# One fp32r mask product per bank and interleaved score products in three attentions of a two-block transformer step

### What does this kernel compute?

```python
# differential attention, per block of 128 queries
s = jnp.einsum('bhmqd,bhmkd->bhmqk', qblk, kh).astype(jnp.float32) * scale
p = jax.nn.softmax(jnp.where(mask, s, -jnp.inf), axis=-1)
a = p[:, :, 0] - lam * p[:, :, 1]
o = jnp.einsum('bhqk,bhkd->bhqd', a.astype(vh.dtype), vh)
of = of * lax.rsqrt(jnp.mean(of * of, axis=-1, keepdims=True) + RMS_EPS)
of = of * subln_g.astype(jnp.float32) * (1.0 - lambda_init)
return o @ w_o
...
# stick-breaking attention
z = jnp.einsum('bhqd,bhkd->bhqk', qblk, k_sb).astype(jnp.float32) * scale
log_one_minus = jnp.where(mask, jax.nn.log_sigmoid(-z), 0.0)
tail = lax.cumsum(log_one_minus, axis=3, reverse=True) - log_one_minus
a = jnp.where(mask, jnp.exp(jax.nn.log_sigmoid(z) + tail), 0.0)
...
# sliding-window attention
s = jnp.where(valid[None, :, None, None], s, MASK_VALUE)
p = jax.nn.softmax(jnp.concatenate([s, sink], axis=-1), axis=-1)[..., :-1]
```

### What does the change do?

The mask (-1e30 where a key is hidden) and the identity are also kept rounded to fp32r. One fp32r product per bank writes the mask over all 512 columns, with the mask repeated by a broadcast, and it now comes first; the score products accumulate on top. Score products alternate between channels 0 to 63 and channels 64 to 127, each into a bank of its own; in the stick-breaking and the sliding-window attention two groups are therefore issued at a time. In the differential attention, the rotated keys are transposed after value pieces 2 and 3, and the scores of groups 0 to 4 lie after value pieces 3 to 7, those of group 5 right behind them. Weights have a buffer for each group. Transposition and weighing follow after the value pieces with a pipeline of two steps, and the norm of the first 128 queries is taken while the second 128 are still being weighed. The first three output pieces are multiplied for one block of queries and then for the other.

```diff
     t.chan = sb(ctx, "chan", [P, N_CH])
...
         d.cos, d.sin, d.mask = sb(c, "cos", [P, 128]), sb(c, "sin", [P, 128]), sb(c, "diff_mask", [P, 512])
...
         d.sq = [sb(c, f"df_sq{i}", [P, HALF]) for i in range(2)]
         d.ss = sb(c, "df_ss", [P, TB * DIFF_HEADS])
...
         d.close = close_tiles(c, "00")
     t.peer = []
...
+    def rows_block(self, n, tb, banks, xh, xl, first, final):
+
+        e, bank = self.e, self.t.bank
+        hi, lo = self.t.hi[n % SPLIT], self.t.lo[n % SPLIT]
...
@@ -568,12 +579,21 @@
     def close_first(self, tag):
         self.turn_split(tag, self.t.resid, lambda tb: self.s.norm_v(("x", tag, tb)))
 
-    def scores(self, bank, n, tb, heads, q_of, k_of, mask):
-        e = self.e
-        for i, h in enumerate(heads):
-            out = bank[:, i * n:(i + 1) * n]
-            e.matmul(out, q_of(h)[..., tb * P:(tb + 1) * P], k_of(h)[..., 0:n], start=True, stop=False)
-            last = e.matmul(out, self.t.ident, mask[:, tb * SEQ:tb * SEQ + n], start=False, stop=True)
+    def masks(self, banks, n, tb, mask):
+
+        c = HALF // n
+        for bank in banks:
+            self.e.matmul(bank[:, :].rearrange("p (c k) -> p c k", c=c), self.t.ident_r[:, :],
+                          bcast(mask[:, tb * SEQ:tb * SEQ + n], 1, c), start=True, stop=False)
+
+    def score_pairs(self, banks, groups, q_of, k_of):
+
+        tb, n, heads = groups[0]
+        for i in range(len(heads)):
+            for w in range(2):
+                h = groups[w][2][i]
+                last = self.e.matmul(banks[w][:, i * n:(i + 1) * n], q_of(h)[..., tb * P:(tb + 1) * P],
+                                     k_of(h)[..., 0:n], start=False, stop=i == len(heads) - 1)
         return last
...
+    def diff_scores(self, g):
+        e, s, t, d = self.e, self.s, self.t, self.t.diff
+        tb, n, heads = DIFF_GROUPS[g]
+        e.wait_ge(*s.turned_copy(("df_kt", min(g, 1), 1)))
+        if g >= 2:
+            e.wait_ge(*s.heads_s(("df_exp", g - 2)))
+        banks = [t.bank[4 + 2 * (g % 2) + m] for m in range(2)]
+        self.masks(banks, n, tb, d.mask_r)
+        for i, h in enumerate(heads):
+            for m in range(2):
+                r = slice(m * HD, (m + 1) * HD)
+                last = e.matmul(banks[m][:, i * n:(i + 1) * n], d.qt[r, h, tb * P:(tb + 1) * P], d.kt[r, h, 0:n],
+                                start=False, stop=i == len(heads) - 1)
+        last.then_inc(s.heads_t.tick(("df_scores", g)), 1)
+
     def diff(self):
...
         for j in range(KT):
...
-            self.rows(begin["diff", "k"] + j, (4, 5, 2, 3), xh[:, j, :], xl[:, j, :], j == 0, j == KT - 1)
+            self.rows(begin["diff", "k"] + j, (4, 5, 6, 7), xh[:, j, :], xl[:, j, :], j == 0, j == KT - 1)
...
-            self.rows(begin["diff", "v"] + j, (4, 5, 6, 7), xh[:, j, :], xl[:, j, :], j == 0, j == KT - 1)
...
+                self.turn_split("df_qt", d.q, lambda tb: s.heads_v(("df_rot_q", tb)))
+        e.wait_ge(*s.turned_copy(("df_qt", 1, 1)))
+        e.wait_ge(*s.heads_s(("df_mask",)))
+        for j in range(KT):
+            self.rows(begin["diff", "v"] + j, (0, 1, 2, 3), xh[:, j, :], xl[:, j, :], j == 0, j == KT - 1)
+            if j == 3:
+                self.diff_scores(0)
+            if j in (2, 3):
+                tb = j - 2
+                e.wait_ge(*s.heads_v(("df_rot_k", tb)))
+                for n in range(2):
+                    self.turn4(4 + 2 * tb + n, d.k[:, tb, n * HALF:(n + 1) * HALF], ("df_kt", tb, n))
+            if j >= 4:
+                self.diff_scores(j - 3)
+        self.diff_scores(len(DIFF_GROUPS) - 1)
         e.wait_ge(*s.evac(("df_v", 1)))
-        for g, step in in_step(len(DIFF_GROUPS), 7):
+        for g, step in in_step(len(DIFF_GROUPS), 2):
             tb, n, heads = DIFF_GROUPS[g]
             if step == 0:
-                if g >= 2:
-                    e.wait_ge(*s.heads_s(("df_exp", g - 2)))
...
-            elif step == 4:
                 e.wait_ge(*s.heads_v(("df_a", g)))
...
-                last = self.turn_weights(bank[4 + g % 2], d.s[g % 3][:, 0, :])
+                last = self.turn_weights(bank[g % 2], d.s[g][:, 0, :])
                 last.then_inc(s.heads_t.tick(("df_turned", g)), 1)
-            elif step == 5:
+            else:
...
-                last = self.weigh(bank[6 + g % 2], d.at[g % 2], tb, heads,
+                last = self.weigh(bank[2 + g % 2], d.at[g % 2], tb, heads,
...
-        self.turn_split("df_ot", d.o, lambda tb: s.heads_v(("df_normed", tb)))
-        e.wait_ge(*s.turned_lo(("df_ot", 1, 1)))
-        self.product_rows(begin["diff", "o"], (4, 5, 6, 7), d.ot_hi, d.ot_lo)
+        self.turn_split("df_ot", d.o, lambda tb: s.heads_v(("df_normed", tb)), 4)
+
+        n = begin["diff", "o"]
+        for tb in range(TB):
+            e.wait_ge(*s.turned_lo(("df_ot", tb, 1)))
+            for j in range(SPLIT):
+                last = self.rows_block(n + j, tb, (0, 1, 2, 3), d.ot_hi[:, j, :], d.ot_lo[:, j, :], j == 0, False)
+                if tb:
+                    last.then_inc(s.used.tick(n + j), 1)
+        for j in range(SPLIT, KT):
+            self.rows(n + j, (0, 1, 2, 3), d.ot_hi[:, j, :], d.ot_lo[:, j, :], False, j == KT - 1)
...
             tb, n, heads = HEAD_GROUPS[g]
-            r = slice((heads[0] % 2) * HD, (heads[0] % 2 + 1) * HD)
-            if step == 0:
+            if step == 0 and g % 2 == 0:
                 if g >= 4:
-                    e.wait_ge(*s.heads_v(("sk_arg", g - 4)))
-                last = self.scores(bank[g % 4], n, tb, heads, lambda h: k.qt[r, h // 2, :],
-                                   lambda h: k.kt[r, h // 2, :], k.mask)
+                    e.wait_ge(*s.heads_v(("sk_arg", g - 3)))
+                banks = [bank[g % 4], bank[g % 4 + 1]]
+                self.masks(banks, n, tb, k.mask_r)
+                last = self.score_pairs(banks, HEAD_GROUPS[g:g + 2], lambda h: k.qt[half(h), h // 2, :],
+                                        lambda h: k.kt[half(h), h // 2, :])
                 last.then_inc(s.heads_t.tick(("sk_scores", g)), 1)
...
+    def diff_exp(self, g):
...
+        e.activation(t.ident_r[:, :], t.ident, ACT.Copy)
+        e.activation(d.mask_r[:, :], d.mask[:, :], ACT.Copy).then_inc(s.heads_s.tick(("df_mask",)), 1)
+        for j in range(KT):
+            self.piece(begin["diff", "q"] + j)
+        self.out_rows("df_q", (0, 1, 2, 3), d.q, begin["diff", "q"] + KT - 1)
+        for j in range(KT):
+            self.piece(begin["diff", "k"] + j)
+            if j == 6:
+                self.turned_copy("df_qt", d.qt, lambda tb, n: 2 * tb + n, HD ** -0.5)
+        self.out_rows("df_k", (4, 5, 6, 7), d.k, begin["diff", "k"] + KT - 1)
+        for j in range(KT):
+            self.piece(begin["diff", "v"] + j)
+            if j in (2, 3):
+                self.turned_copy("df_kt", d.kt, lambda tb, n: 4 + 2 * tb + n, 1.0, (j - 2,))
+            if j >= 5:
+                self.diff_exp(j - 5)
+        self.out_rows("df_v", (0, 1, 2, 3), d.v, begin["diff", "v"] + KT - 1)
+        groups = len(DIFF_GROUPS)
+        for k in range(groups + 1):
+            if k + 3 < groups:
+                self.diff_exp(k + 3)
+            if k == 3:
+                e.preload_act_table_set("sqrt_and_others")
+            if k < groups:
+                self.turn_weights(k, "df", t.bank[k % 2], d.at[k % 2])
+            if k:
+                tb, n, heads = DIFF_GROUPS[k - 1]
+                c = len(heads)
+                e.wait_ge(*s.heads_t(("df_weighed", k - 1)))
+                e.activation(d.o[:, tb, heads[0] * P:(heads[0] + c) * P], t.bank[2 + (k - 1) % 2][:, 0:c * P],
+                             ACT.Copy).then_inc(s.heads_s.tick(("df_o", k - 1)), 1)
+            if k == 3:
+                self.diff_root(0)
+        self.diff_root(1)
+        self.turned_hi("df_ot", d.ot_hi, 4)
...
             if step == 1:
-                e.wait_ge(*s.heads_t(("sk_scores", g)))
+                e.wait_ge(*s.heads_t(("sk_scores", g - g % 2)))
...
+        for j in range(KT):
+            self.piece(begin["diff", "q"] + j)
+        work = self.rotate("df_q", d.q)
+        for j in range(KT):
+            self.piece(begin["diff", "k"] + j)
+            next(work, None)
+        work = self.rotate("df_k", d.k)
+        for j in range(KT):
+            self.piece(begin["diff", "v"] + j)
+            next(work, None)
+            next(work, None)
+            if j >= 4:
+                self.diff_max(j - 4)
+            if j >= 5:
+                self.diff_weights(j - 5)
+        groups = len(DIFF_GROUPS)
+        for k in range(groups + 1):
+            if k + 4 < groups:
+                self.diff_max(k + 4)
+            if k + 3 < groups:
+                self.diff_weights(k + 3)
+            if k:
+                self.diff_squares(k - 1)
+            if k == 2:
+                self.diff_var(0)
+            elif k == 4:
+                self.diff_norm(0)
+        self.diff_var(1)
```

(185 more changed lines are left out.)

14 lines of the change are left out of this document (4 added, 10 removed).

### Where does the old version spend its time?

One profiled execution on the slowest core, in us unless ns is written; L12 is line 12 of the kernel. 1 busy time (PEld: TensorE's weight loads), 2 busy tenths in 40 slices (PEclk: granted clock), 3 DMA queues, 4 the chain that ended last, 5 costly groups with the idle time before them and its releaser, 6 DMA issues.

```text
span 3550.0 us, 53943 instructions
## 1 busy us (share of the span) xinstructions
PE 3181.8 (90%) x20556; PEld 2861.2 (81%) x20556; DVE 2265.4 (64%) x4017; ACT 1728.9 (49%) x2978; POOL 27.2 (1%) x52
## 2 busy tenths in 40 slices
PE   7889987899998989977999997978888898998797
PEld 6579987888887779977988886967687797986697
DVE  4359989756665559989766665557555555555554
ACT  3245567645553544577544554445333444443443
POOL 0000000000000000000000000000000000000000
PEclk9689999999998899999999998989899898997899
DMA  5035532355554145522455554533100454551354
GB/s 182 24 113 179 188 116 84 126 189 193 193 195 170 54 143 184 185 97 89 145 189 195 192 193 146 187 132 123 40 1 31 165 185 152 187 190 69 101 190 137
DMA packets 136928, 501.78 MB, mean 141 GB/s; under 512 B 15328, under 2 KB 15344, under 8 KB 136416
## 3 DMA queue, kind: packets, MB, share of 16 engines
q1 hardware_dynamic: 131040, 477.16, 39.4%
q0 software_dynamic: 5632, 21.17, 1.8%
HBM read 497.22 MB, written 1.05 MB: 140 GB/s over the span
## 4 chain that ended last, share of the span: by engine, by line
PE 83%; DVE 10%; ACT 4%; issue 2%; DMA 2%; POOL 0%; ACTq 0%; DVEq 0%; POOLq 0%; SPq 0%
PE bank L525 12%; PE bank L527 12%; PE bank L526 12%; PE bank L538 5%; PE bank L543 5%; PE bank L541 5%; PE bank L539 5%; PE bank L540 5%; PE bank L542 5%; PE bank L711 2%; PE bank L575 2%; PE bank L576 2%; DVE hot_j L1845 2%; PE bank L961 1%; PE bank L971 1%
## 5 line engine op out<-in xcount | busy, mean ns | idle before, releaser
L1581 DVE TENSOR_TENSOR w_lo<-w_raw,w_hi 128x1024 fp32r<-128x1024 f32 x910 | 1113.1, 1224 | 630.1 <-ACT w_hi L1086 621.7
L1086 ACT ACTIVATE w_hi<-w_raw 128x1024 fp32r<-128x1024 f32 x910 | 955.9, 1051 | 363.1 <-PE bank L527 180.8
L525 PE MATMUL bank<-xt_hi,w_hi 128*128 128x256 f32 x3872 | 1100.4, 284 | 25.0 <-DVE xt_lo L1591 13.5
L526 PE MATMUL bank<-xt_lo,w_hi 128*128 128x256 f32 x3872 | 1088.2, 281 | 0.0
L527 PE MATMUL bank<-xt_hi,w_lo 128*128 128x256 f32 x3872 | 1087.9, 281 | 0.0
L525 PEld LDWEIGHTS bank<-xt_hi,w_hi 128*128 128x128 f32 x3872 | 735.4, 190 | 34.7 <-DVE xt_lo L1591 16.9
L526 PEld LDWEIGHTS bank<-xt_lo,w_hi 128*128 128x128 f32 x3872 | 735.3, 190 | 3.7
L527 PEld LDWEIGHTS bank<-xt_hi,w_lo 128*128 128x128 f32 x3872 | 735.0, 190 | 0.0
L711 PE MATMUL bank<-hot_i,hot_j 128*128 128x128 f32 x1024 | 141.6, 282 | 93.1 <-DVE hot_j L1845 92.7
L711 PEld LDWEIGHTS bank<-hot_i,hot_j 128*128 128x128 f32 x1024 | 125.7, 193 | 104.1 <-DVE hot_j L1845 104.1
L538 PE MATMUL bank<-w_hi,act_hi 128*128 128x512 f32 x512 | 199.4, 389 | 2.7 <-DVE act_lo L1871 2.7
(11 more groups left out here) (438 smaller groups left out, 4506.5 us busy)
## 6 DMA issues: line engine op xcount, KB each, us to landing
w_raw<-in_peer_u SPq DMA_DIRECT2D x256, 512.0 KB, 3.2
w_raw<-in_peer_v SPq DMA_DIRECT2D x256, 512.0 KB, 3.2
w_raw<-in_ffn_in SPq DMA_DIRECT2D x176, 512.0 KB, 3.3
w_raw<-in_ffn_out SPq DMA_DIRECT2D x88, 512.0 KB, 4.3
w_raw<-in_w_qkv SPq DMA_DIRECT2D x24, 512.0 KB, 3.5
w_raw<-in_peer_q SPq DMA_DIRECT2D x16, 512.0 KB, 3.2
w_raw<-in_rw_rk SPq DMA_DIRECT2D x16, 512.0 KB, 3.2
w_raw<-in_kv_k SPq DMA_DIRECT2D x12, 512.0 KB, 3.2
```

Source lines behind the costliest of these rows:

```text
L525: e.matmul(out, wh, xh[:, k, :], start=k == 0, stop=False)
L526: e.matmul(out, wh, xl[:, k, :], start=False, stop=False)
L1086: e.activation(self.t.hi[m % SPLIT][:, :], self.t.raw[m % RAW][:, :], ACT.Copy).then_inc(s.weights_hi.tick(m), 1)
L1581: e.tensor_tensor(t.lo[m % SPLIT][:, :], t.raw[m % RAW][:, :], t.hi[m % SPLIT][:, :].bitcast(F32), ALU.subtract).then_inc(s.weights_lo.tic ...
```

### How long did it take before?

| | before |
|---|---|
| median of three runs | 3528.98 us |
| profiled execution, its own time | 3551.79 us |
| span of the profile | 3550.0 us |
| mean granted TensorE clock | 0.945 |
| PE / PEld busy | 90% / 81% |
| DVE / ACT busy | 64% / 49% |
| PE's share of the chain that ended last | 83% |

### What did the forecast say?

The prediction took TensorE to set the end where the change acts. Savings of 40 us in the differential attention and 14 in each later one sum to 68, less 3 for clock: 3529 - 65 = 3464 us, range 3442 to 3494.

### Faster or slower?

The edit saved 2.7% of the run time.

The changed kernel takes 3443.53 us (median of four runs, 3441.32 to 3447.44), against 3530.46 us for the kernel before (four runs, 3527.24 to 3556.51). The ratio is 0.9731, with a 95% interval of 0.9686 to 0.9777: 2.7% faster. By that ratio the 3528.98 us of before become 3434 us. Single runs of the kernel before spread by 29 us, and its profiled execution (3551.79 us) is a long one, so the two traces differ by more than the medians do: the spans are 3550.0 and 3439.5 us. One run of the kernel before, in the second set of experiments, took 9829.6 us at a mean clock of 0.318, and no figure here counts it.

A forecast was written before the change was run, and what follows sets the result against it.

The forecast's parts named there:

- the price of the products: All three attentions: removed 256-key mask products cost 1.15 us (low clock) or 0.63 (high); about 20 us TensorE work lost each.
- The halves in turn: Score products on alternate halves of the channels may overlap; counted for little, with no size given.
- The differential attention: Scores and half the softmax slide under the value pieces: 89 us becomes 35 + 14, 40 us saved.
- The later two attentions: Stick-breaking and sliding-window: about 53 us instead of 67 with fill and drain, 14 us saved each.
- close to 3 us per group: Later two attentions: ScalarE and VectorE take this for each of 12 groups, giving about 53 us with fill and drain.
- The clock: At the seams: 3 us of the summed 68 us gain lost to the clock.
- the rival in which these fall to half clock: Value pieces add about 24 us, weight rests 25, later attentions win nothing: about 3540 us; chance of within 1%: 0.05.

The follow-up runs named there:

- the second set of experiments: Two kernels against the kernel before: masks alone with its mask left f32 (3479.26 us), and masks alone with fp32r masks behind each score (3534.38 us).
- masks alone: Against the kernel before: one fp32r mask product per bank ahead of the scores, old differential-attention order, halves not alternating; 3469.89 us, ratio 0.9786.

### Why the prediction had the direction right and the size wrong

**The outcome and its main cause.** The kernel became 2.7% faster (3443.53 us against 3530.46 us, ratio 0.9731). The forecast was 3464 us, 65 us less, with a range of 3442 to 3494. The gain was 87 us by the medians and 95 by the ratio; by the ratio the 3528.98 us of before become 3434 us, below that range, while the median of 3443.53 us lies just inside it. The main cause is that 64-row score products and 128-row mask products no longer follow one another by turns. With one mask product per bank put ahead of the scores, still in f32 and with the old order of the differential attention, the kernel took 3479.26 us against 3544.55 (ratio 0.9808): about 1.9 of the 2.7%. With fp32r masks but the old turns, one mask behind each score, it took 3534.38 us (0.9971), 0.3%; with those fp32r masks put ahead of the scores, one per bank, and nothing else moved, 3469.89 us (0.9786). That it is the change of row count, and not that score and mask write the same columns, is read from the traces and not from a run of its own: TensorE's weight loads stand still for 0.33 us also where a 128-row product into another bank follows the scores.

**The step that failed: the price of the products.** The prediction took the mask's own 0.63 us at the high clock and 1.15 at the low as the sum to be won, left the scores at their old price and found 20 us of TensorE work per attention. In truth the rows of the kernel before charged both products with the change between them. A score product of 256 keys took 0.63 us between masks and 0.27 among its like, at the same clock, and 1.15 against 0.51 at the low clock. A pair of score and mask took 1.26 us by turns; apart, the score takes 0.27 and half a bank of f32 mask 0.98 / 2 = 0.49, together 0.76. So the two changes of row count in a pair cost about 0.25 us each, and 32 pairs an attention make 0.5 x 32 = 16 us at the high clock, an estimate. TensorE's busy time fell by 28 us in the stick-breaking attention (62.4 to 34.4) and by 31 in the sliding-window attention (62.4 to 31.6), not by 20. The Trainium skill has the rule in "TensorEngine Tiling (Array Packing)", section Key Properties: changing the tiling mode, and not merely the tile, drains TensorE. The trace agrees with that rule: in the kernel before, the weight loads stood still for 0.33 us ahead of each mask and of the score behind it, and eight loads followed one another once the turns were gone.

**Where the missing 30 us lie.** The traces show 98 us won in the stretches that the forecast summed, against its 68: 57 for 40 in the differential attention, 16.5 for 14 in the stick-breaking and 24.4 for 14 in the sliding-window attention. Another 12 us separate the two traces outside these stretches, 7 of them between the two later attentions, where the change edits no product.

**The halves in turn** (score products alternating between channels 0 to 63 and 64 to 127) were counted for little, and that held: the whole change with the scores of each half kept together gave 0.9725 against 0.9731, and without the new order it was 0.9786 against 0.9784.

**The differential attention** was forecast to win 40 us: value stretch 14 us longer, 35 us left behind it, where 89 us stood. The value stretch grew by 5 us (27.1 to 32.1) and 28.9 us were left of 91.1, so 57 us were won. Scores at the old price do make the 14 us: 16 products of 128 keys at 0.42 us and 12 of 256 keys at 0.63 are 14.3 us, where the trace has 5.4. With the old products in the new order that stretch grew by 21 us, and TensorE was busy for every moment of 42 us in it. The new order by itself (scores between the value pieces, the products as before) gave 41 us (3501.91 us, ratio 0.9887); its differential attention took 80 us instead of 118. The same products kept TensorE busy for 70 us of it instead of 98, as they moved from a clock of 0.62 to one of 1.00, and its idle time there fell from 20 us to 10. With cheap products already there the order added about 20 us (masks alone 3469.89 us, with the order 3447.55 us, neither with the halves in turn). The two parts overlap and do not add up.

**The later two attentions** were forecast at 53 us each for 67. Stick-breaking came to 51.8: scores and masks made up 64% of its chain of waits before and 16% after, and the engine with most work is now ScalarE (41.6 us busy of 52, VectorE 37.5), as the prediction said. Sliding-window came to 42.3: the step "close to 3 us per group" was oversized for it. Both engines do about 29 us of work there, 2.4 us for each of 12 groups. Some of that difference is the clock, too: the same old products took 66.7 us in one trace, where the opening ran at 0.56, and 54.8 us in another, where it ran at 1.00. So up to 12 of the 24 us won there may be the luck of one execution.

**The clock** was forecast to take back 3 us at the seams. No loss is seen: behind the values the granted clock rose from 0.62 to 0.87, and it stayed at 1.00 among the value pieces, so the rival in which these fall to half clock did not appear, not even with the old products between them.

### What carries over to other kernels?

When a 64-row product and a 128-row product alternate, take the price of neither from its row: look for a hole in the weight loads before each, and group products of like row count before making any of them cheaper in type. A PE busy for 100% of a window can hide such holes. And when two parts of a change relieve the same engine in the same stretch, forecast them together: here moving the products under other work was worth 41 us while they were dear and about 20 once they were cheap.

### What was not expected of the hardware?

- A change between 64 and 128 rows costs about 0.25 us at the high clock, whether the 128-row product is f32 (pair 1.26 us) or fp32r (pair 0.94 us, where score and mask apart take 0.27 and about 0.12).
- Issued among its like, an f32 product of 64 rows and 256 columns took 0.27 us, and one of 128 rows and 256 columns 0.43 us (four instructions in 0.86 us, in the expert scores). The two instructions of the 64-row product thus come every 0.13 us, even when all use the same half. Why 64 rows take less than 128 was not tried.
- Alternating the halves made products of 128 columns cheaper (eight in 1.09 us instead of 1.64) and products of 256 columns not at all (four in 1.06 against 1.07).
- The clock in the opening of the sliding-window attention is not the same in each execution: 24 us of the same old products ran at 0.56 in one and at 1.00 in another. That fits the spread of 29 us between runs of the kernel before, and is not shown to be all of it.
